# Rows by way of DRAM, boundary in token tiles, slabs in the output steps, retention scores in row halves

## The diff under test

1. Rows. The gates of both layers of the first block, the final gain, and the two gates of the pooling layer are no longer made into rows by diagonals and a product with ones. TensorE turns the columns into 8 or 16 rows of 128, ScalarE copies them out and writes them to DRAM, and a DMA reads each quarter back onto all 128 partitions (six rows, `rows_d`). `row_of`, `gate_row`, `diag_row` and `gate_diagonals` go.
2. Boundary. The last residual of layer 0, its sum of squares, the root, the reciprocal, the diagonal and the turning of `x` go in two halves of 128 tokens.
3. Slabs. The sixteen loads of layer 1's attention bias are issued at slots 116 to 131 of layer 0 and not at slots 4 to 19 of layer 1.
4. Retention scores. Two heads are multiplied one after the other in alternate row halves, into banks 4 and 5. The Fourier stage moves from bank 7 to banks 4, 4, 4, 5, from step 18 to 19, and has its second product in the same step; `ada_w` sums stay in bank 7 to step 27 or 25.

```diff
-SLAB_SLOTS = ({g: 2 for g in range(20, 28)}, {g: 1 for g in range(4, 20)})
+SLAB_SLOTS = ({g: 2 for g in range(20, 28)}, {g: 1 for g in range(116, 132)})
-NA0, RET0, FFT0, CONV0, LN0 = 7, 16, 18, 10, 24
+NA0, RET0, FFT0, CONV0, LN0 = 7, 16, 19, 10, 24
+FFT_BANKS = (4, 4, 4, 5)
...
# TensorE, start of layer 1
-                    pe.wait_ge(xn_ok, l + 1)
-                    for n in range(8):
-                        for kk in range(2):
-                            for t in range(TT):
+                    for t in range(TT):
+                        pe.wait_ge(xn_ok, 2 + t)
+                        for n in range(8):
+                            for kk in range(2):
...
# TensorE, retention scores and the Fourier stage
-                    if 0 <= h < HEADS:
+                    if 0 <= h < HEADS and h % 2 == 0:
...
+                        if h >= 4:
+                            pe.wait_ge(ft_lo, l * NCH + h // 2 - 1)
                         for j in range(TT):
-                            mm = pe.matmul(ps[:, 4, j * SEQ:(j + 1) * SEQ],
-                                           k_[lo:lo + 64, h // 2, j * P:(j + 1) * P],
-                                           q_[lo:lo + 64, h // 2, :], start=True, stop=True)
-                        mm.then_inc(rt_scores, 1)
+                            for head in (h, h + 1):
+                                lo = 64 * (head % 2)
+                                mm = pe.matmul(ps[:, 4 + head % 2, j * SEQ:(j + 1) * SEQ],
+                                               k_[lo:lo + 64, h // 2, j * P:(j + 1) * P],
+                                               q_[lo:lo + 64, h // 2, :], start=True, stop=True)
...
+                def turn_gate(half):
+                    pe.wait_ge(t_row, 4 * l + 2 * half)
+                    pe.wait_ge(ada_read, ada_event(l, (GATE_AT[l], OUT_STEP + 1)[half]) + 1)
+                    if half == 0:
+                        pe.wait_ge(rt_var, l * 4 + 4)
+                    mm = pe.matmul(ps[0:8, 6, 0:P], mod[:, 0, 32 + 8 * half:40 + 8 * half], ident, start=True, stop=True)
+                    if l == 0 and half == 0:
+                        mm = pe.matmul(ps[0:KT, 6, P:2 * P], cl("final_g", 0, KT), ident, start=True, stop=True)
+                    mm.then_inc(t_row, 1)
...
-                def row_of(n):
-                    pe.wait_ge(dg_ok, n + 1)
-                    if n > 4 * l:
-                        pe.wait_ge(row_ok, n)
-                    pe.matmul(ps[:, 7, :], ones[:, :], diag, start=True, stop=True).then_inc(row_ps, 1)
...
-            def gate_row(v, q, bank_):
-                pe.matmul(ps[:, bank_, :], ones[:, :], dg2(v, q), start=True, stop=True).then_inc(t_ps, 1)
...
# ScalarE, output steps
+                    if t == OUT_STEP:
+                        act.wait_ge(dg_ok, 32 * l + 32)
+                        act.wait_ge(rt_p, l * HEADS + HEADS)
+                        act.dma_start(gate_rows[0], wide_row(1 + l, 0)).then_inc(row_ok, 16)
+                        act.wait_ge(na_pv, l * HEADS + HEADS)
+                        act.dma_start(gate_rows[1], wide_row(1 + l, 1)).then_inc(row_ps, 16)
...
-                        act.wait_ge(row_ps, n + 1)
-                        act.activation(row, ps[:, 7, :], ACT.Copy).then_inc(row_ok, 1)
...
# ScalarE, start of layer 1
-                    rsqrt_std(var_ok, l + 1, small[:, 42:44], std_ok)
+                    for t in range(TT):
+                        act.wait_ge(res_ok if t else ssum_ok, 4 if t else 3)
+                        done, n = (ssq_ok, 8) if t else (ssum_ok, 4)
+                        act.activation(sp_[:, t, :], x2[:, t, 3 * GRP:D], ACT.Square, accum_out=small[:, 56 + 4 * t:57 + 4 * t]
+                                       ).then_inc(done, 1)
+                        act.wait_ge(done, n)
+                        act.activation(small[:, 40 + t:41 + t], small[:, 56 + 4 * t:57 + 4 * t], ACT.Sqrt,
+                                       bias=small[:, 42 + t:43 + t], scale=1.0 / D).then_inc(std_ok, 1)
...
# VectorE, every step: the Fourier remainder after the second slot of the next step
+                        if i == 1:
+                            channels_lo(t - 1)
...
-            def diag_row(src):
-                for j in range(4):
-                    ins = dve.tensor_scalar(diag[:, j * P:(j + 1) * P], ident, src[:, j:j + 1], None, ALU.mult)
-                ins.then_inc(dg_ok, 1)
```

More of the change, by code:

```diff
@@ L105 @@
           {**spread(2, 2, [1, 2, 2, 2, 3, 3, 3]), **spread(3, 11, [3] * 4 + [2] * 2), **spread(4, 18, [3] * 2 + [2] * 5),
-           **spread(5, 26, [3, 3, 2, 2, 3, 3])}]
+           **spread(5, 26, [3, 4, 1, 2, 3, 3])}]
 ADA_FIN = [{11: 2, 17: 4, 18: 0, 27: 5, 28: 1, 34: 3}, {9: 2, 10: 0, 17: 3, 25: 4, 28: 1, 32: 5}]
 ADA_SUMMED = [(0, 1, 3), (0, 1)]
-ADA_BANKS = [7 if t <= 17 else 5 for t in range(STEPS)]
-ADA_FIN_BANKS = [ADA_BANKS, [4 if t == 28 else b for t, b in enumerate(ADA_BANKS)]]
+GATE_AT = [next(t for t, j in f.items() if j == 0) for f in ADA_FIN]
+ADA_BANKS = [[7 if t <= last else 5 for t in range(STEPS)] for last in (27, 25)]
+ADA_FIN_BANKS = [ADA_BANKS[0], [4 if t == 28 else b for t, b in enumerate(ADA_BANKS[1])]]
+FFT_BANKS = (4, 4, 4, 5)
 ADA_AHEAD = range(8, SMALL_STEP)
@@ L447, in program, with as_rows, wide_row @@
         ht = ptr
-        diag = ptr[:, 0, :]
-        row = dec[:, :]
+        gate_rows = (dec[:, :], ptr[:, 0, :])
+        staged = bm[:, 2 * P:3 * P]
+        gain_staged = bm[:, P:2 * P]
+        def as_rows(r, c0=0, c1=KT, n=1):
+            a = rows_d[r:r + n, c0 * P:c1 * P].rearrange("v (c p) -> c v p", p=P)
+            return a if n > 1 else a[:, 0, :]
+        def wide_row(r, q, n=1):
+            return bass.AP(rows_d.tensor, r * D + q * GRP, [[0, P], [1, n * GRP]])
         def bc(a, n):
@@ L623, in _ @@
                                  ).then_inc(w_landed[g % RING], 16)
[L624 to L632, removed]
+                    for layer in range(DEPTH) if l == 0 else ():
+                        if g == min(SLAB_SLOTS[layer]):
+                            if layer:
+                                sp.wait_ge(small_mul, 4)
+                            else:
+                                sp.wait_ge(h_lo, 8)
+                        if g in SLAB_SLOTS[layer]:
+                            first = sum(n for at_, n in SLAB_SLOTS[layer].items() if at_ < g)
+                            for i in range(first, first + SLAB_SLOTS[layer][g]):
+                                slab_load(layer, i // 2, i % 2)
                     for layer, q, after in X_OUT_AT:
@@ L892, in _ @@
                                                start=True, stop=True)
-                        mm.then_inc(xT_ps, 1)
+                            if t == TT - 1:
+                                mm.then_inc(xT_ps, 1)
                 def mixers(t):
@@ L975, in mixers @@
                         for kt in range(TT):
-                            mm = pe.matmul(ps[:, 7, 0:2 * FREQ], fx[:, kt, g * P:(g + 1) * P], dft[:, kt, :],
+                            mm = pe.matmul(ps[:, FFT_BANKS[g], 0:2 * FREQ], fx[:, kt, g * P:(g + 1) * P], dft[:, kt, :],
                                            start=kt == 0, stop=kt == TT - 1)
                         mm.then_inc(ft_uv, 1)
[L979 to L984, removed]
@@ L1001, in ada_first, with channels @@
                         ada_sum(ADA_SUMMED[l].index(j) % 2, 0, ADA_FIN_BANKS[l][t])
+                def turn_gate(half):
[7 more added lines that the diff above has]
+                    mm.then_inc(t_row, 1)
+                def channels(t):
+                    g = (t - FFT0) // 2
+                    if 0 <= g < NCH and (t - FFT0) % 2 == 0:
+                        pe.wait_ge(ft_uv_sb, l * NCH + g + 1)
+                        c, b = tb("dft_c"), FFT_BANKS[g]
+                        pe.matmul(ps[:, b, 0:SEQ], c[:, 0:P], uv[:, g % 2, 0:SEQ], start=True, stop=False)
+                        pe.matmul(ps[:, b, 0:SEQ], c[:, P:2 * P], uv[:, g % 2, SEQ:2 * SEQ], start=False,
+                                  stop=True).then_inc(ft_y, 1)
                 def ada_middle(t, i):
@@ L1025, in _ @@
                         bank0 = 4 if l == 0 and p == 2 else 2 * (p % 2)
+                        if i == 2:
+                            channels(t)
+                        if (t, i) == (SMALL_STEP - 1, 3):
+                            turn_gate(0)
                         if i:
@@ L1257, in _ @@
                             ada_sums_turn(20, 0)
+                            pe.wait_ge(t_gp, 1)
+                            pe.wait_ge(t_row, 8)
+                            for v in range(2):
+                                mm = pe.matmul(ps[0:KT, 1, v * P:(v + 1) * P], mod[:, v, 32:48], idm, start=True, stop=True)
+                            mm.then_inc(t_row, 1)
                         slot_N(g, 4 * i, k0, s == 0, s == n - 1, LAT + CTX_TILES, None if i else 20)
@@ L1638, in _ @@
                 if l:
```

(97 more changed lines are left out.)

123 lines of the change are left out of this document (44 added, 79 removed).

## What the kernel has to compute

```python
def first_block(x, c, ...):                 # DEPTH = 2
    c_act = silu(c)
    for l in range(DEPTH):
        shift, scale, gate = split(c_act @ w_ada[l] + b_ada[l], 3)
        h = rmsnorm(x, norm_g[l]) * (1 + scale) + shift
        z = h @ w_in[l]                      # 2048 -> 13 pieces of 512
        o_fft = fourier_mix(f_x, w_fft[l]) * silu(f_g)
        o_na  = neighbourhood_attention(na_q, na_k, na_v, na_rel_bias[l]) * silu(na_g)
        o_ret = retention(r_q, r_k, r_v, ...) * silu(r_g)    # 8 heads of 64
        o_cv  = conformer_conv(cv_a, cv_b, ...) * silu(cv_g)
        y = concat([o_fft, o_na, o_ret, o_cv]) @ w_out[l]
        x = x + gate[:, None, :] * y
    return rmsnorm(x, final_g)

def second_block(x, c, ctx, c_ctx, ...):    # layer 0 is pooling, layer 1 is latent attention
    for i in range(2):
        shift, scale, gate = split(silu(c) @ ada_w[i] + ada_b[i], 3)       # gate_c likewise from c_ctx
        h_lat, h_ctx = modulated rms norms of x and ctx
        y_lat, y_ctx = pool_branch(...) if i == 0 else mla_branch(...)
        x = x + gate * rms_norm(y_lat, post_norm[i])
        if i == 0: ctx = ctx + gate_c * rms_norm(y_ctx, post_norm[i])
    return x
```

## Where the time went without the edit

| what | value |
|---|---|
| time, median of 3 runs | 2238.98 us |
| the profiled execution's own time, and its span | 2243.8 us, 2242.2 us |
| TensorE busy (matmul) | 2148.4 us, 96% |
| VectorE, ScalarE, GpSimd busy | 1486.7 us (66%), 962.2 us (43%), 201.0 us (9%) |
| chain that ended last | TensorE 76%, DMA 10%, VectorE 8%, ScalarE 3%, issue 2% |
| DMA | 509.57 MB, mean 227 GB/s |
| TensorE's idle time in 0 to 100, 100 to 300, 300 to 500, 500 to 700 us | 31.5, 16.4, 2.7, 13.0 us |
| the same in 700 to 900, 900 to 1000, 1000 to 1200, 1200 to 1800 us | 0.7, 1.5, 6.2, 2.1 us |
| the same in 1800 to 2000, 2000 to 2242 us | 7.6, 12.0 us |

### One profiled run, no edit

One profiled execution on the slowest core, in us unless ns is written; L12 is line 12 of the kernel. 1 busy time (PEld: TensorE's weight loads), 2 busy tenths in 40 slices (PEclk: granted clock), 3 DMA queues, 4 the chain that ended last, 5 costly groups with the idle time before them and its releaser, 6 DMA issues.

```text
span 2242.2 us, 32987 instructions
## 1 busy us (share of the span) xinstructions
PE 2148.4 (96%) x13650; PEld 1801.0 (80%) x13650; DVE 1486.7 (66%) x1914; ACT 962.2 (43%) x1353; POOL 201.0 (9%) x385
## 2 busy tenths in 40 slices
PE   5979999999889999999999999999999989999997
PEld 3768878887878878876888888787777989988876
DVE  0445879876655888865796666667776878445654
ACT  2324555554334554555632222223446444444443
POOL 2201111100011111100010100000100001000000
PEclk8989999999999999999999999999999999999999
DMA  9989787787598777776484645554875788422253
GB/s 372 400 262 322 275 308 242 273 299 253 158 308 295 251 275 250 240 276 234 146 306 157 218 131 190 159 180 150 281 258 174 230 261 280 135 66 66 89 188 132
DMA packets 225453, 509.57 MB, mean 227 GB/s; under 512 B 36064, under 2 KB 40288, under 8 KB 222752
## 3 DMA queue, kind: packets, MB, share of 16 engines
q1 hardware_dynamic: 170320, 300.23, 40.3%
q0 software_dynamic: 54304, 202.79, 26.4%
q10 hardware_dynamic: 688, 4.55, 0.5%
HBM read 499.13 MB, written 8.39 MB: 226 GB/s over the span
## 4 chain that ended last, share of the span: by engine, by line
PE 76%; DMA 10%; DVE 8%; ACT 3%; issue 2%; SPq 1%; POOL 0%; DVEq 0%; ACTq 0%; POOLq 0%
PE ps L775 22%; PE ps L776 21%; PE ps L777 21%; DMA w_raw<-in_w_in 3%; PE ps L831 3%; DMA ada_raw<-in_ada_w 3%; DVE ada_acc L2176 2%; DVE wl L2256 1%; PE ps L1437 1%; DMA rsw<-in_ada_w 1%; ACT wh L1541 1%; DMA w_raw<-in_mla_in 1%; DMA w_raw<-in_w_out 1%; PE ps L963 1%; DMA ada_fourth<-in_ada_w 1%
## 5 line engine op out<-in xcount | busy, mean ns | idle before, releaser
L2263 DVE TENSOR_TENSOR wl<-w_raw,wh 128x1024 fp32r<-128x1024 f32 x280 | 334.2, 1222 | 228.2 <-ACT wh L1541 227.4
L1541 ACT ACTIVATE wh<-w_raw 128x1024 fp32r<-128x1024 f32 x280 | 291.5, 1056 | 377.2 <-PE ps L777 249.2
L1594 ACT ACTIVATE wh<-w_raw 128x1024 fp32r<-128x1024 f32 x220 | 230.8, 1058 | 433.8 <-PE ps L777 383.6
L2256 DVE TENSOR_TENSOR wl<-w_raw,wh 128x1024 fp32r<-128x1024 f32 x220 | 266.8, 1221 | 176.9 <-ACT wh L1594 176.5
L775 PE MATMUL ps<-hh,wh 128*128 128x256 f32 x1280 | 372.7, 291 | 8.4 <-DVE hl L2316 7.7
L776 PE MATMUL ps<-hh,wl 128*128 128x256 f32 x1280 | 362.1, 283 | 0.0
L777 PE MATMUL ps<-hl,wh 128*128 128x256 f32 x1280 | 361.6, 282 | 0.0
L2176 DVE SCALAR_TENSOR_TENSOR ada_acc<-ada_raw,cpad,ada_acc 128x1024 f32<-128x1024 f32 x264 | 330.9, 1280 | 17.7 <-DMA ada_raw<-in_ada_w 15.6
L775 PEld LDWEIGHTS ps<-hh,wh 128*128 128x128 f32 x1280 | 243.7, 190 | 33.1 <-issue 20.8
L775 PE MATMUL ps<-wh,act_hl 128*128 128x512 f32 x640 | 256.6, 401 | 0.2 <-DVE wl L2256 0.2
L776 PE MATMUL ps<-wh,act_hl 128*128 128x512 f32 x640 | 253.3, 396 | 0.0
(11 more groups left out here) (383 smaller groups left out, 3332.9 us busy)
## 6 DMA issues: line engine op xcount, KB each, us to landing
ada_raw<-in_ada_w POOLq DMA_DIRECT2D x272, 512.0 KB, 5.2
w_raw<-in_w_in SPq DMA_DIRECT2D x208, 512.0 KB, 5.7
w_raw<-in_pool_in SPq DMA_DIRECT2D x72, 512.0 KB, 4.6
w_raw<-in_w_out SPq DMA_DIRECT2D x64, 512.0 KB, 5.5
w_raw<-in_mla_in SPq DMA_DIRECT2D x56, 512.0 KB, 4.7
ada_fourth<-in_ada_w POOLq DMA_DIRECT2D x48, 512.0 KB, 6.0
w_raw<-in_pool_out SPq DMA_DIRECT2D x48, 512.0 KB, 4.9
w_raw<-in_mla_out SPq DMA_DIRECT2D x32, 512.0 KB, 3.8
```

Of the source, the lines that this page charges most:

```text
L1541: act.activation(wh[:, g % RING, :], w_raw[:, g % RING, :], ACT.Copy).then_inc(w_hi, 1)
L1594: act.activation(wh[:, r, :], w_raw[:, r, :], ACT.Copy).then_inc(w_hi, 1)
L2256: dve.tensor_tensor(wl[:, r, :], w_raw[:, r, :], wh[:, r, :].bitcast(F32), ALU.subtract).then_inc(w_lo, 1)
L2263: dve.tensor_tensor(wl[:, g % RING, :], w_raw[:, g % RING, :], wh[:, g % RING, :].bitcast(F32), ALU.subtract).then_inc(w_lo, 1)
```

## Timing with the edit

Run time stayed within half a per cent, down by 0.38%.

| what | before | after |
|---|---|---|
| time, median of 12 runs | 2239.89 us (2236.51 to 2245.78) | 2233.75 us (2224.84 to 2236.54) |
| ratio of the changed kernel to the one before | | 0.9962, 95% interval 0.9951 to 0.9973 |
| the profiled execution's own time, and its span | 2243.8 us, 2242.2 us | 2234.48 us, 2232.9 us |

What follows compares the result with a forecast made beforehand. TensorE, busy 96% of the span, was taken to bound the kernel. Gains of 17 + 9 + 3 + 1 = 30 us, less 5 us given back, gave 2214 us, range 2204 to 2229 us.

Steps and rivals of the forecast that it cites:

- 30 us of gains: Whole kernel: the forecast savings from rows 17, retention scores 9, layer boundary 3 and slab loads 1 us.
- 5 us given back: Allowance for layer 0's ada_w load waits, scores of heads 4 to 7 awaiting the Fourier remainder, and DRAM trips in ScalarE's queue.
- the first one: Where most of the change acts, TensorE idles only a few us, so removed matmul time should nearly all come off.
- Rows, 17 us forecast: First block and pooling layer: products with ones costing 12.4 and 7.5 us give way to small products of about 2.8 us.
- Scores, 8.9 us forecast: Retention scores: 64 entries at 18.0 us should cost 9.1 us, like attention scores in alternate row halves; 8.9 us less.
- the wait of the scores for the Fourier remainder: Scores of heads 4 to 7 wait for VectorE's remainder, written after two weight slots of the next step; within 5 us.
- The way to slower that it named: TensorE waits for Fourier remainder or row copies in most steps concerned: eight 5 us waits, 2249 us; slower given 0.07.
- Boundary, 3 us forecast: Between layers: half the tokens per step starts the first turn about 3 us earlier; the second half hides behind its turns.
- Slabs, "1 us at most": Slab loads leave a stretch where a weight load took 13.99 us, but little reached TensorE: 1 us at most.

## Review

### Why the prediction missed its range

Forecast were 2214 us, a sum of 30 us of gains less 5 us given back. Measured were 2233.75 us against 2239.89 us: right in direction, outside the range of 2204 to 2229 us. Even the direction owes part to luck: of the 12.3 us that the profiles show from weight slot 64 on (some 325 us into the kernel; up to there both kernels do the same work), 5.5 us lie in the latent attention, for which nothing was forecast.

**The main cause.** The forecast matmul work came off TensorE, but in the first block most of that time turned into new waits of TensorE on engines and transfers that keep their own order. About 18 us of matmul time went there (8.9 us of scores and twelve products with ones of 0.86 us each, less some 1 us of small products), and from slot 64 to the block's end it took 774.2 us in place of 778.5 us, 4.3 us less. TensorE idled 32.6 and 31.4 us there in place of 23.9 and 21.0 us, and was at the lower clock for 17.0 and 20.4 us in place of 13.6 us. So the step that failed is the first one, that matmul time removed where TensorE idles for only a few us "should nearly all come off the end", and with it the term of 5 us for all that is given back. The clearest part is the retention scores with the Fourier stage that had to move for them: the scores' matmul time fell from 18.0 to 9.1 us, yet with this part alone undone the kernel took 2233.04 us, the same as with it. In layer 0 the stretch that has these stages became 2.4 to 3.5 us longer (150.1 and 150.5 us before, 152.9 and 153.6 us after), in layer 1 about 3 us shorter.

**Rows, 17 us forecast.** Products with ones of 19.9 us went and 2.5 us of small products came. In the chain of the kernel before, each of the twenty removed products is worth 0.86 us, 17.2 us in all, since the busy time of a group counts the tail that the next matmul overlaps:

```profile
553.62 0.86 PE ps L1063 x2
```

In the pooling layer the eight products should give 6.9 us; its stretch is 2.4 us shorter (means of two). TensorE's idle time there rose by 2.8 us; the new waits show for most of that, 1.37 us for a weight remainder and 0.87 us more at the turning of the context among them. The attention layer behind it, where nothing was removed from TensorE, is 5.5 us shorter: TensorE's waits for VectorE's weight remainders there fell from 7.4 to 3.7 us, after VectorE and ScalarE had shed row copies and diagonals. That this came of VectorE's having less to do was not isolated by a run, and the 5.5 us are not firm either: with the scores, or the slab loads, as before, which alters nothing in that layer, it took 448.7 and 450.0 us, where the changed kernel took 446.9 and 446.0 us and the kernel before 452.0 and 451.9 us. No run had the rows alone as before, so what they are worth by themselves stays open.

**Scores, 8.9 us forecast.** Right as work, nearly nothing as time. Here the 5 us for all that is given back ("I take 5 us for these") were too few. The Fourier stage now does in one step what had two: ScalarE must copy the first product out within two weight slots, but the copies stood behind a decay that waited 4.61 us for VectorE, a table load of 1.28 us and a root. TensorE waited 2.42, 1.66 and 1.66 us in layer 0, and the same within 0.01 us in the three other profiles with this order. With the copies moved ahead these waits went and the kernel took 2230.2 us (with overlapping ranges), but waits of 1.90 and 1.12 us then appeared ahead of the next scores and 1.44 us ahead of the layer norm's sum: scores and Fourier share bank 4, and VectorE frees it only behind ten convolution taps and two weight remainders. The prediction named the wait of the scores for the Fourier remainder and had it within the 5 us. It did not name the wait for the copies. In the changed kernel the copies cost 5.7 us in layer 0 and the scores do not wait; with the copies ahead the scores and the layer norm wait 4.4 us there. The way to slower that it named, eight waits of 5 us for the remainder or the row copies, was of the right kind and far too large: there were five waits for the Fourier copies, 6.4 us in all, and none for the row copies.

The table load lasts 1.28 us in every trace here, and where nothing else holds it up the next activation starts 0.01 us later. The Trainium skill, ScalarE: Activation LUTs, section What ACT_TABLE_LOAD costs, has about 1283 ns, which the trace bears out, and a drain of 1380 ns behind it, which the trace does not show; the measurement decides.

**Boundary, 3 us forecast.** The forecast looked at the start of the first turn and not at the start of the first weight slot. The first turn's wait did fall from 6.17 to 4.77 us. But the turns then went tile by tile, so that no chunk was whole before the second half of them: VectorE's 13 us of work on the chunks began 6.5 us after the first turn instead of 2.2, and TensorE waited 2.28 us for it after the turns. With the old order put back and the split kept, the wait went, the first weight slot of layer 1, with the turning ahead of it, took 18.3 us instead of 19.1 to 19.6 (18.5 before the change), and the kernel took 2231.38 us, which overlaps the changed kernel's range. The term of 3 us counted the start of the turns, and by these figures the split is worth between 0.2 and about 1.2 us. The first of the turns run at the lower clock, which TensorE has after this idle time with either order.

**Slabs, "1 us at most".** The stall that they caused in layer 1 was larger than counted, as waits for `ada_w` and the half clock behind them: that stretch became 3.8 to 7.3 us shorter. It came up again where the loads went: the output steps of layer 0 became 5.9 to 6.6 us longer, with new waits for weight remainders. The prediction did not look at what the new place would do. With the loads put back the kernel took 2233.72 us, no different. The loads have packets of 256 B, and a 512 KB weight load took 8.6 us beside them and 6.5 us without. The Trainium skill, DMA: Bandwidth & Descriptors, section Specifications, gives 512 B as the least transfer for line rate; that fits, but no run here had the same bytes in larger packets.

**Scatter.** The first 320 us, the same work in both kernels, vary by 6.6 us over eight profiles, and single runs of the kernel before by up to 17 us within one series. Effects of 1 to 4 us are therefore read from stretches between slots here and not from medians.

### What to carry to other kernels

Price a removed matmul by the gap that it leaves between its neighbours, and only where no other engine is due within that gap; then read, on each engine that feeds the new order, what stands ahead of the operation that TensorE will now wait for. Two stages that share a PSUM bank are coupled through the slowest engine that empties it. A load that is moved out of a stretch short of DMA needs a stretch with DMA to spare, and a split stage brings something only if its consumer can start on the first half.

### What was not expected of the hardware

- A short wait can cost more than itself: behind the 2.43 us wait in layer 0's output steps of the changed kernel the granted clock was at half for 3.4 us, and weight slots 116 to 132 (half of these steps), whose waits add up to 5.0 us, took 5.9 us longer than before although two products with ones, 1.7 us, had gone from them. It does not always happen. In these slots four of the five profiles with the slab loads there have 3.4 to 6.8 us at half and one, with a wait of 2.90 us, has none; the three without the loads have none. In weight slots 64 to 104 (layer 0's scores and Fourier stage) three of the four profiles with the waits for the Fourier copies have 3.4 to 6.8 us at half, and none of the four without them.
- Two score products in alternate row halves, into two banks, cost half of what they cost one after the other: 9.1 us in place of 18.0 us for the same 64 entries.
- Large loads land later beside loads of small packets: with 5,480 packets under 512 B in 45 us (4,929 of them of 256 B) the weight loads' landing time was 8.6 us and not 6.5 us, at a lower mean rate (268 and not 286 GB/s). Whether the size of the packets does it or the added megabyte is not shown.
